# Transposing prompt attention weights three entries behind their scores instead of two

### Which function is being tuned?

```python
def mla_attend(q_lat, q_rope, ckv, kr, mask):
    s = jnp.einsum('bqhc,bkc->bhqk', q_lat, ckv) + jnp.einsum('bqhr,bkr->bhqk', q_rope, kr)
    s = s.astype(jnp.float32) * MLA_SCALE
    if mask is not None:
        s = jnp.where(mask[None, None], s, -jnp.inf)
    p = jax.nn.softmax(s, axis=-1).astype(ckv.dtype)
    return jnp.einsum('bhqk,bkc->bqhc', p, ckv)
...
def finish_layer(h, p, o_lat, o_gla, r_g, w_uv, ...):
    o_mla = jnp.einsum('bshc,chd->bshd', o_lat, w_uv).reshape(B, S, MLA_WIDTH)
```

### Which lines change?

Transpositions of prompt weights (T of a P entry) go from step e + 2 to e + 3; those of S and N stay at e + 2. The weighted sum goes from e + 3 to e + 4, the merged outputs (M) from e + 5 to e + 6. ScalarE scales the unit that ended four entries back, not three, and does so ahead of the exponential of the same step where the entry is P, S or N.

```diff
             if x[0] in "PSN":
-                turns.setdefault(e + 2, []).append(("T", e))
+                turns.setdefault(e + (3 if x[0] == "P" else 2), []).append(("T", e))
             if x[0] == "P" and x[3] == x[4] - 1 and x[2] in (4, 0):
-                turns.setdefault(e + 5, []).append(("M", x[1] * 2 + (x[2] == 0)))
+                turns.setdefault(e + 6, []).append(("M", x[1] * 2 + (x[2] == 0)))
             if x[0] == "W" and x[2] == 4:
                 turns.setdefault(e + 3, []).append(("O", x[1]))
...
                 for t in turns.get(e, []):
                     turn(t)
-                if 3 <= e < NE + 3 and entries[e - 3][0] == "P":
-                    weighted(e - 3)
+                if 4 <= e < NE + 4 and entries[e - 4][0] == "P":
+                    weighted(e - 4)
...
+            def scaled(e):
+                if 4 <= e < NE + 4 and entries[e - 4][0] == "P" and entries[e - 4][3] == entries[e - 4][4] - 1:
+                    _, h, b = entries[e - 4][:3]
+                    mg = h * 2 + (b < 4)
+                    act.wait_ge(*at("p_pv", e - 4))
+                    act.wait_ge(*at("d_rc", (h, b)))
+                    if mg >= 2:
+                        act.wait_ge(*at("p_t", ("M", mg - 2)))
+                    act.activation(out=OB[mg % 2].v(b % 4), in_=PS[7].v(slice(0, 128)), func=AF.Identity, scale=stat(2, u_idx[(h, b)])).then_inc(*sig("a_os", (h, b)))
+
+            for e in range(NE + 8):
+                first = e < NE and entries[e][0] in "PSN"
+                if first:
+                    scaled(e)
                 if e < NE:
                     x = entries[e]
...
-                if 3 <= e < NE + 3 and entries[e - 3][0] == "P" and entries[e - 3][3] == entries[e - 3][4] - 1:
...
+                if not first:
+                    scaled(e)
```

More of the change, by code:

```diff
@@ L1151, in build_program @@
             if x[0] in "PSN":
-                turns.setdefault(e + 2, []).append(("T", e))
+                turns.setdefault(e + (3 if x[0] == "P" else 2), []).append(("T", e))
             if x[0] == "P" and x[3] == x[4] - 1 and x[2] in (4, 0):
-                turns.setdefault(e + 5, []).append(("M", x[1] * 2 + (x[2] == 0)))
+                turns.setdefault(e + 6, []).append(("M", x[1] * 2 + (x[2] == 0)))
             if x[0] == "W" and x[2] == 4:
                 turns.setdefault(e + 3, []).append(("O", x[1]))
-        turn_log = [t for e in range(NE + 6) for t in turns.get(e, [])]
+        turn_log = [t for e in range(NE + 8) for t in turns.get(e, [])]
         turn_at = {t: i for i, t in enumerate(turn_log)}
@@ L1334, in weighted @@
                 x.then_inc(*sig("p_pv", e))
-            for e in range(NE + 6):
+            for e in range(NE + 8):
                 if e < NE:
```

### Where does the old version spend its time?

One profiled execution on the slowest core, in us unless ns is written; L12 is line 12 of the kernel. 1 busy time (PEld: TensorE's weight loads), 2 busy tenths in 40 slices (PEclk: granted clock), 3 DMA queues, 4 the chain that ended last, 5 costly groups with the idle time before them and its releaser, 6 DMA issues.

```text
span 2303.4 us, 38442 instructions; the slowest of 8 cores (2285.9 to 2303.4 us)
## 1 busy us (share of the span) xinstructions
PE 2048.0 (89%) x13896; PEld 1233.1 (54%) x13896; DVE 903.5 (39%) x1854; ACT 643.0 (28%) x1346; POOL 107.0 (5%) x189
## 2 busy tenths in 40 slices
PE   4869889999777787696789999999999999999599
PEld 2436444444544454464446666666666666666355
DVE  3767533332455555425562222222222100002663
ACT  3545323323444344344440111011011111111321
POOL 0000000001000101000000000000000000001000
PEclk9989999999999999898889999999999999999899
DMA  9573173466485656545447555433443334335551
GB/s 226 157 140 70 37 119 56 74 102 101 64 123 84 101 91 99 111 134 140 117 116 134 113 108 108 90 69 70 74 74 72 64 76 77 76 63 147 156 131 68
DMA packets 94152, 232.14 MB, mean 101 GB/s; under 512 B 11792, under 2 KB 57872, under 8 KB 84496
## 3 DMA queue, kind: packets, MB, share of 16 engines
q0 software_dynamic: 43792, 157.53, 39.8%
q1 hardware_dynamic: 50176, 72.16, 10.5%
HBM read 352.43 MB, written 43.14 MB: 172 GB/s over the span
## 4 chain that ended last, share of the span: by engine, by line
PE 73%; DVE 8%; DMA 7%; issue 7%; ACT 4%; DVEq 1%; ACTq 0%; SPq 0%
PE ps L1663 47%; PE ps L383 16%; PE ps L1222 8%; PE ps L1314 2%; DMA arena<-xT_nat 1%; DMA ckv_out<-arena 1%; DMA gp_out<-arena 1%; DMA arena<-xT_own 1%; DMA arena<-h_d 1%; DVE arena L1468 1%; DVE arena L1843 1%; DVE arena L1887 1%; DVE arena L1424 1%; ACT arena L1752 1%; DVE arena L1417 0%
## 5 line engine op out<-in xcount | busy, mean ns | idle before, releaser
L1663 PE MATMUL ps<-arena 128*128 128x364 bf16 (+1 forms) x7986 | 1254.5, 319 | 78.7 <-DVE arena L1853 28.9
L1663 PEld LDWEIGHTS ps<-arena 128*128 128x128 bf16 x7986 | 782.6, 98 | 550.4 <-issue 99.8
L383 PE MATMUL ps<-arena 128*128 128x512 bf16 (+8 forms) x2972 | 484.0, 325 | 63.6 <-DVE arena L845 25.7
L383 PEld LDWEIGHTS ps<-arena 128*128 128x128 bf16 (+3 forms) x2972 | 251.5, 105 | 288.0 <-issue 106.3
L1222 PE MATMUL ps<-arena 128*128 128x128 bf16 (+3 forms) x2044 | 260.1, 280 | 24.7 <-DVE arena L1468 17.9
L1876 DVE TENSOR_TENSOR arena<-ps,arena 128x364 f32<-128x364 f32 (+1 forms) x132 | 70.6, 535 | 430.4 <-PE ps L1663 429.9
L1776 ACT ACTIVATE arena<-arena 128x364 f32<-128x364 f32 (+1 forms) x132 | 67.0, 507 | 540.9 <-DVE arena L1876 540.9
L1222 PEld LDWEIGHTS ps<-arena 128*128 128x128 bf16 x2044 | 146.8, 101 | 99.2 <-issue 37.4
L1372 ACT ACTIVATE arena<-ps,arena 128x1024 bf16<-128x1024 f32 (+4 forms) x116 | 104.7, 905 | 162.9 <-DVE arena L1419 96.4
L1898 DVE TENSOR_TENSOR arena<-arena 128x364 f32<-128x364 f32 (+1 forms) x45 | 24.1, 536 | 283.9 <-ACT arena L1790 277.3
L1314 PE MATMUL ps<-arena 128*128 128x128 bf16 x704 | 60.2, 225 | 55.7 <-ACT arena L1372 16.7
(11 more groups left out here) (151 smaller groups left out, 1089.8 us busy)
## 6 DMA issues: line engine op xcount, KB each, us to landing
arena<-w_gu_p POOLq DMA_DIRECT2D x44, 1024.0 KB, 8.6
arena<-w_down_p POOLq DMA_DIRECT2D x16, 1408.0 KB, 9.9
arena<-xT_nat SPq DMA_DIRECT2D x16, 1024.0 KB, 7.1
arena<-c_ckvT POOLq DMA_DIRECT2D x16, 1024.0 KB, 17.4
arena<-c_ckv POOLq DMA_DIRECT2D x16, 1024.0 KB, 12.0
wple_d<-w_ple_p POOLq DMA_DIRECT2D x16, 576.0 KB, 10.7
arena<-wple_d POOLq DMA_DIRECT2D x16, 576.0 KB, 8.9
wo_d<-w_out_p POOLq DMA_DIRECT2D x16, 512.0 KB, 5.8
```

The source lines that it names most:

```text
L383: return pe.matmul(out, lhsT=lhsT, rhs=rhs, start=start, stop=stop, skip_group_check=True)
L1663: return pe.matmul(out, lhsT=lhsT, rhs=rhs, start=start, stop=stop, skip_group_check=True)
```

### What were the times without the change?

| | before |
|---|---|
| median of 3 runs | 2300.01 us (2299.43 to 2311.14) |
| profiled execution, its own time | 2305.14 us |
| span of its slowest core (of 2285.9 to 2303.4) | 2303.4 us |
| TensorE (PE) busy | 2048.0 us, 89% |
| VectorE (DVE) busy | 903.5 us, 39% |
| ScalarE (ACT) busy | 643.0 us, 28% |
| exponentials of the attention stage (L1372) | 586.1 to 957.7 us |

### What happened to the run time?

About level: a run takes 0.38% more time than it did.

The changed kernel is slower: 2313.07 us (median of 20 runs) against 2303.81 us (20 runs) of the kernel before. The ratio is 1.0038, with a 95% interval of 1.0029 to 1.0048, or 9 us. It lies above the predicted range. Some executions run at a lower clock on the cores of one die (0 to 3 or 4 to 7) or of both, and take longer, up to 2601 us here; they are left out of every ratio, but not of the medians, and of the last run's profile, which is of such an execution, only the unaffected cores 0 to 3 are read.

A forecast was written before the change was run, and what follows sets the result against it. The attention stage was taken as bound by its fixed-order loop with three ring buffers, no engine full. About 40 us gained less 27 us for double turns gave 13 us, or 2287, shaded to 2289 us; range 2268 to 2307.

The forecast's parts named there:

- the gain: In the attention stage, shorter waits of TensorE, scaling ahead and earlier VectorE copies together save about 40 us.
- What bounds the stage: Attention stage, 583 to 963 us: a fixed-order loop with three ring buffers, no engine full; TensorE's 90 us idle is all winnable.
- Transpositions no longer wait for an exponential: TensorE, transposing three entries back, no longer waits for an exponential two entries old: 16.7 us in 19 cases saved.
- VectorE's copies ready sooner: VectorE's 56.0 us of waits for transpositions shrink and minima start earlier; a third, 19 us, counted as gain.
- The waits for copies: TensorE's 34 us of waits for copies L1468, at L1222 and L1314, keep their distance of one step and stay.
- The pairs: Two transpositions in one turn through one PSUM buffer, some 16 places, stall TensorE 1.7 us each: up to 27 us lost.
- Scaling ahead: On ScalarE, scaling before the exponential takes most of the 4.8 us of waits behind L1396.
- the way to the other side: Double turns cost all 27 us, earlier copies give nothing as ScalarE awaits sums; 16.7 us saved: about 2312 us; slower 0.17.

The follow-up runs named there:

- the last run: 17 prompt transpositions put off into the step of a sample one, on the kernel with sums four back and all transpositions two back: 0.9979 of the kernel before.

### Why was the prediction wrong?

The main cause of the 9 us: the change brings 17 transpositions of prompt weights into the same step as a transposition of sample weights, and both use one PSUM buffer. TensorE then idles until VectorE, in program order, has taken the fresh minima and copied the first. Taking the pairs apart, by moving the sample transpositions one step later too, turned the changed kernel's 1.0038 into 0.9943 of the time before (22 us less). Building only the 17 pairs onto a kernel without them raised it from 0.9909 to 0.9979 (16 us more).

The step of the prediction that failed is the gain. It added up 40 us of gain, less 27 us of loss for the pairs, to 13 us faster. The loss was about right. But the same move without the pairs, with the sample transpositions at three as well, gained only 11 to 13 us (0.9952 with the scaling behind the exponential, 0.9943 with it ahead), and 13 less 22 is the loss of 9 us that was measured.

Point by point, as the prediction had it (waits are those of core 3 in the attention stage):

- What bounds the stage. The prediction called it a loop in which no engine is full, with 90 us of idle TensorE as all there is to win. The loop is right. The limit is not quite: the fastest variant, with the weighted sums four entries back and all transpositions left at two, took 22 us off the stage, and 9.4 of them were busy time of TensorE (284.6 to 275.2 us for the same matmuls, at 0.98 in place of 0.97 of the clock). The prediction had no term for the clock.
- Transpositions no longer wait for an exponential, 16.7 us gained. The wait went (0.6 us are left), but the time did not come with it. In the fastest variant just named this wait was 32.6 us, and the kernel 21 us under the kernel before. With prompt and sample transpositions moved to three as well (no pairs), the kernel took 0.9952 of the time before in place of 0.9909: moving them cost 10 us where the prediction had a gain.
- VectorE's copies ready sooner, 19 us gained, a third of 56.0 us. VectorE's wait for transpositions did fall, from 56.0 to 24.6 us, but its wait for fills at the first minimum rose from 10.6 to 40.0 us. ScalarE's wait for minima fell from 96.4 to 43.5 us, but it now waits 60.7 us in place of 8.3 for weighted sums. No run shows any of the 19 us in the time: taken by itself, the later transposition cost 10 us. The third was a guess, with no row behind it.
- The waits for copies, 34 us, "keep their distance of one step and stay". This held. Those of the weighted sums fell from 17.9 to 3.5 us and those of the transpositions rose from 16.3 to 42.4 us, but 11.0 of these are inside pairs; the rest is 34.9 us against 34.2. What was not seen is that they could go: with the sums two steps behind their transpositions (four and two entries) they were 9.5 us, and that was the fastest variant.
- The pairs, up to 27 us of loss at 1.7 us each. Named, counted (16 for 17) and roughly sized: 16 us by building them, 22 us by taking them away. In the trace of the changed kernel a pair waits 1.2 us on the mean, 21.1 us in all.
- Scaling ahead, most of 4.8 us gained, and ScalarE's new wait as part of the way to the other side. Neither shows: with the scaling put back behind the exponential the changed kernel took 1.0047 in place of 1.0038, and scaling ahead alone on the kernel before gave 1.0013, with an interval that holds 1. With the scaling put back, ScalarE's 60.7 us of waits for sums fell to 24.0 us, and the kernel was no faster: that much was slack.

Read from one variant to the next: the later sums (and merged outputs) gave 21 us, the later transpositions took 10 back, the pairs cost 22, and scaling ahead gave 2, which is within its noise; that makes the 9 us by construction, so it is a way to share them out and no separate proof. The error was to add waits seen in a table as if each could be cashed; here the waits that were taken away came back on other rows. The prediction's time for the other side, 2312 us, came close, and partly by luck: its own terms (27 us lost, 16.7 saved) give 2310, it stood on the 2300.0 us of three runs where twenty give 2303.8, and it had the saving of 16.7 us, which does not show, in place of the 11 to 13 us that do.

What stays open is why moving the transpositions to three costs 10 us even without pairs. Between the two variants with the scaling behind the exponential, TensorE is idle 77.3 us in the stage with the transpositions at three and 75.0 with them at two, but busy 282.8 us and 275.2: about three quarters of the cost is busy time for the same matmuls, at a granted clock of 0.95 against 0.98. Why the clock is lower no run shows. For the idle part the traces show a candidate: an exponential that reuses one of the three buffers PB, where the exponentials are written, must wait for the transposition of three exponentials back, and that wait of ScalarE for transpositions is 6.4 us with the transpositions at two and 26.3 us with them at three. A fourth buffer, that would tell, was not tried.

The Trainium skill, "Perfetto Trace Analysis", section "Matmuls", asks that independent groups rotate through PSUM banks, so that the evacuation of one overlaps the next group. The trace agrees as far as the single buffer goes: the longest stall of a pair, 2.54 us, is a transposition that waits for that buffer's copy. No run here adds a second one.

### What carries over to other kernels?

When a software pipeline's stages move by different offsets, list which pieces now fall into the same step and share a buffer, and cost each such collision by what the evacuating engine does ahead of the copy, here up to two minima of 1.2 us before a copy of 0.29 us. Keep pieces that share one buffer at the same offset (that took 22 us off here), or give them two buffers, which was not tried. Look at the distance between a copy and its reader too: widening it from one step to two cut the 34 us of waits for copies to 9.5. A wait at the head of a table is not a gain: the fastest kernel here had twice the wait that the change had set out to remove. Move one offset at a time.

### What did the runs show of the hardware?

TensorE's granted clock moved with these small edits, and it did not follow the total of idle time. With the sums four entries back and all transpositions at two, the stage ran at 0.98 and took 275.2 us of busy time on the mean, with 75.0 us idle. With all transpositions at three it ran at 0.95 with 77.1 us idle and 284.6 us busy, and the kernel before at 0.97, with more idle time, 87.6 us, and the same 284.6 us busy. The 17 pairs, built onto the first of these, brought it to 0.94 and 285.8 us for the same instructions (cores 0 to 3), which is half of what they added to the stage; taking the pairs out of the changed kernel gave back only 2.6 us of busy time (287.2 to 284.6) of 18.5. On the slowest core of the changed kernel, 6, the stage took longest, at the lowest clock:

```profile
584.00:972.00 388.00, 291.71 (x2593) 189.03 (x2635) 212.88 (x447) 158.89 (x335) 30.57 (x42) 0.92 0.60 88
```

On core 3 the clock's records hold only 1.0 and 0.5, that is 2.4 and 1.2 GHz, so 0.94 is a stage that mostly ran at 2.4 GHz and fell to 1.2 GHz for short stretches: 5 times without the pairs, 13 times with them. TensorE's longest wait in these two stages is 2.9 us, and half of its waits there are 1.1 us or less: the clock fell without any longer gap. Which of the short waits bring it down, the runs do not show. The Trainium skill, "TensorE: Matmul & The Clock Gate", section "A second HAM failure mode: psum-queue depth-cycling", tells of a kernel whose short idle spells between groups of matmuls made the clock swing between these two levels; the 5 and 13 falls here agree with it. With the clock goes a difference between cores that do the same work: the stage took 376.3 to 388.2 us in one execution of the changed kernel, at 0.95 and 0.92.
